# Inverting 32-wide instead of 16-wide diagonal blocks on VectorE, with two products fewer on TensorE, from the second block of tokens on

## The diff under test

From unit 4 on (`wide(n)`) VectorE inverts blocks of 32, in 31 steps of 128 columns instead of 15 of 64; the tiles for it lie in `swp`, which is free at that time, with 2 rows shuffled ahead instead of 4. The inverse is handed over at slot 35 instead of 29. TensorE goes from blocks of 32 to 64 with the first product (slot 36 instead of 32) and the second (slot 38 instead of 34), and the two products with `Q` fall away. Units 0 to 3 keep the blocks of 16. New masks are loaded, and a wait for `attn_ready` moves.

```diff
 HALVES = 4
-OCT = 16
-ROWS = 4
-YSTEPS = 4
-OSTEPS = 1 + 3 * (OCT - 1)
+WIDE_FROM = HEADS
+
+
+def wide(n):
+    return n >= WIDE_FROM
+
+
+def block_of(n):
+    return 32 if wide(n) else 16
+
+
+def rows_of(n):
+    return 2 if wide(n) else 4
+
+
+def block_steps(n):
+    return 1 + 3 * (block_of(n) - 1)
+
+
+def steps_done(n):
+    return sum(block_steps(q) for q in range(n))
+
+
+def y_done(n):
+    return sum(2 if wide(q) else 4 for q in range(n))
...
         consts = sb("consts", [P, 4, P])
-        lmask = sb("lmask", [P, 3, P])
-        octs = sb("octs", [P, 2 + ROWS, SUB * OCT])
+        lmask = sb("lmask", [P, 6, P])
+        eye_w = sb("eyew", [P, block_of(WIDE_FROM)])
         para = sb("para", [P, HEADS, PAR])
...
+        def block_tile(n, i):
+
+            width = SUB * block_of(n)
+            return swp[:, width * i:width * (i + 1)]
+
+        def in_blocks(n, x):
+            return x.rearrange("p (t j) -> p t j", j=block_of(n))
+
+        def inverse_of(n):
+            return in_blocks(n, bE[:, 0:SUB * block_of(n)])
 
         def block_step(n, i):
 
-            return OSTEPS * n + 1 + ROWS + 2 * i + min(i, OCT - 1 - ROWS)
-
-        def by_oct(ap):
-            return ap.rearrange("p (t b j) -> p t b j", t=SUB, j=OCT)
+            return steps_done(n) + 1 + rows_of(n) + 2 * i + min(i, block_of(n) - 1 - rows_of(n))
+
+        def by_block(n, ap):
+            return ap.rearrange("p (t b j) -> p t b j", t=SUB, j=block_of(n))
...
                     four(bF, yk, yq).then_inc(S["kk_out"], 1)
-                if s == 32:
+                if s == (36 if wide(n) else 32):
                     e.wait_ge(S["lvl_mask"], n + 1)
                     e.wait_ge(S["k_nat"], n + 1)
                     e.wait_ge(S["t_ready"], n + 1)
                     four(bE, Lm, T).then_inc(S["x_out"], 1)
-                if s == 34:
+                if s == (38 if wide(n) else 34):
                     e.wait_ge(S["x_ready"], 2 * n + 1)
                     e.wait_ge(S["u_first"], n + 1)
                     e.wait_ge(S["lt_ready"], n + 1)
@@ -632,10 +657,10 @@
                         m = e.matmul(sub(bB, t)[0:64, 64:128], sub(X, t)[64:128, 0:64], sub(U, t)[64:128, 64:128], start=True,
                                      stop=True)
                     m.then_inc(S["y_out"], 1)
-                if s == 36:
+                if s == 36 and not wide(n):
                     e.wait_ge(S["q_ready"], 2 * n + 1)
                     four(bB, X, Q).then_inc(S["y_out"], 1)
-                if s == 38:
+                if s == 38 and not wide(n):
                     e.wait_ge(S["q_ready"], 2 * n + 2)
                     e.wait_ge(S["attn_ready"], n + 1)
                     four(bF, X, Q).then_inc(S["y_out"], 1)
@@ -646,6 +671,7 @@
                     t = (s - 46) // 4
                     if t == 0:
                         e.wait_ge(S["u_next"], n + 1)
+                        e.wait_ge(S["attn_ready"], n + 1)
                     e.wait_ge(S["g_state"], SUB * n + t)
                     e.matmul(sub(bB, t), sub(yk, t), s_gdn(n), start=True, stop=True).then_inc(S["ks_out"], 1)
                     e.matmul(sub(bF, t), sub(yq, t), s_gdn(n), start=True, stop=True)
@@ -927,6 +953,8 @@
                     e.wait_ge(S["proj_evac"], UNIT * m + RK + 1)
                     e.wait_ge(S["rot_q"], m)
                     e.wait_ge(S["r_upd"], m)
+                    if m:
+                        e.wait_ge(S["u_first"], m)
                     e.activation(swp[0:64, :], pr[64:128, 0, :], ACT.Copy).then_inc(S["swap_k"], 1)
                     e.activation(swp[64:128, :], pr[0:64, 0, :], ACT.Copy).then_inc(S["swap_k"], 1)
                 if s == 44:
...
-                if s == 32:
+                if s == (36 if wide(n) else 32):
                     e.wait_ge(S["x_out"], 2 * n + 1)
                     e.activation(X, bE, ACT.Copy).then_inc(S["x_ready"], 1)
                 if s == 40:
-                    e.wait_ge(S["y_out"], YSTEPS * n + 3)
+                    e.wait_ge(S["y_out"], y_done(n + 1) - 1)
                     e.wait_ge(S["x_out"], 2 * n + 2)
                     e.activation(by_sub(X)[64:128, :, 0:64], by_sub(bE)[64:128, :, 0:64], ACT.Copy).then_inc(S["x_ready"], 1)
                 if s == 32:
...
 
-                    e.stream_shuffle(octs[:, 2 + i % ROWS, :], octs[:, 0, :], [OCT * (q // OCT) + i for q in range(32)]).then_inc(
-                        S["oct_steps"], 1)
+                    width = block_of(n)
+                    e.stream_shuffle(block_tile(n, 2 + i % rows_of(n)), block_tile(n, 0),
+                                     [width * (q // width) + i for q in range(32)]).then_inc(S["oct_steps"], 1)
 
                 if s == 8 and n % HEADS == 0:
                     e.wait_ge(S["gc_exp"], n // HEADS + 1)
@@ -1343,37 +1372,42 @@
                     e.wait_ge(S["kk_out"], n + 1)
                     e.wait_ge(S["beta_d"], n + 1)
                     e.tensor_tensor(LT, bB, bD, ALU.mult).then_inc(S["lt_ready"], 1)
+                inverse, part = inverse_of(n), in_blocks(n, block_tile(n, 1))
                 if s == 19:
                     e.wait_ge(S["oct_masked"], n + 1)
-                    e.tensor_reduce(near, by_oct(Lm).rearrange("p t b j -> p t j b"), AX.X, ALU.add).then_inc(S["oct_steps"], 1)
-                    e.wait_ge(S["oct_steps"], OSTEPS * n + 1)
-                    for i in range(ROWS):
+                    e.wait_ge(S["r_upd"], n + 1)
+                    e.tensor_reduce(in_blocks(n, block_tile(n, 0)), by_block(n, Lm).rearrange("p t b j -> p t j b"), AX.X,
+                                    ALU.add).then_inc(S["oct_steps"], 1)
+                    e.wait_ge(S["oct_steps"], steps_done(n) + 1)
+                    for i in range(rows_of(n)):
                         row_of_block(i)
                 for i in (2 * (s - 20), 2 * (s - 20) + 1):
-                    if not (20 <= s < 28 and i < OCT - 1):
+                    if not 0 <= i < block_of(n) - 1:
                         continue
-                    if n == 0 and i == 0:
-                        e.wait_ge(S["eye8_ready"], 1)
+                    if i == 0 and n in (0, WIDE_FROM):
+                        e.wait_ge(S["eye8_ready"], 2)
                     if i == 0:
                         e.wait_ge(S["k_nat"], n + 1)
-                    before = inv8 if i else eye8.unsqueeze(1).to_broadcast([P, SUB, OCT])
+                    eye = eye_w[:, :] if wide(n) else eye8
+                    before = inverse if i else eye.unsqueeze(1).to_broadcast([P, SUB, block_of(n)])
                     e.wait_ge(S["oct_steps"], block_step(n, i - 1) + 2 if i else block_step(n, 0))
-                    e.tensor_tensor(part8, near_row(i), before[:, :, i:i + 1].to_broadcast([P, SUB, OCT]),
-                                    ALU.mult).then_inc(S["oct_steps"], 1)
+                    e.tensor_tensor(part, in_blocks(n, block_tile(n, 2 + i % rows_of(n))),
+                                    before[:, :, i:i + 1].to_broadcast([P, SUB, block_of(n)]), ALU.mult).then_inc(S["oct_steps"], 1)
                     e.wait_ge(S["oct_steps"], block_step(n, i) + 1)
-                    e.tensor_tensor(inv8, before, part8, ALU.add).then_inc(S["oct_steps"], 1)
-                    if i + ROWS < OCT - 1:
-                        row_of_block(i + ROWS)
-                if s == 29:
-                    e.wait_ge(S["oct_steps"], OSTEPS * (n + 1))
-                    e.tensor_tensor(by_oct(U), inv8.unsqueeze(2).to_broadcast([P, SUB, P // OCT, OCT]),
-                                    lmask[:, 1, :].rearrange("p (b j) -> p b j", j=OCT).unsqueeze(1).to_broadcast(
-                                        [P, SUB, P // OCT, OCT]), ALU.mult).then_inc(S["u_first"], 1)
+                    e.tensor_tensor(inverse, before, part, ALU.add).then_inc(S["oct_steps"], 1)
+                    if i + rows_of(n) < block_of(n) - 1:
+                        row_of_block(i + rows_of(n))
+                if s == (35 if wide(n) else 29):
+                    whole = [P, SUB, P // block_of(n), block_of(n)]
+                    e.wait_ge(S["oct_steps"], steps_done(n + 1))
+                    e.tensor_tensor(by_block(n, U), inverse.unsqueeze(2).to_broadcast(whole),
+                                    lmask[:, 4 if wide(n) else 1, :].rearrange("p (b j) -> p b j", j=block_of(n)).unsqueeze(
+                                        1).to_broadcast(whole), ALU.mult).then_inc(S["u_first"], 1)
                     e.wait_ge(S["u_first"], n + 1)
                     e.transpose(T, U).then_inc(S["t_ready"], 1)
-                if s in (34, 36):
+                if s in (34, 36) and not wide(n):
                     at = (s - 34) // 2
-                    e.wait_ge(S["y_out"], YSTEPS * n + at + 1)
+                    e.wait_ge(S["y_out"], y_done(n) + at + 1)
                     e.wait_ge(S["u_first"], n + 1)
                     if at == 0:
```

(34 more changed lines are left out.)

## What the kernel has to compute

```python
CHUNK = 64
kk = jnp.einsum("bhncd,bhnsd->bhncs", k, k)
lower = jnp.where(strict, beta[..., :, None] * kk * decay, 0.0)
a_mat = jnp.broadcast_to(eye, lower.shape) + lower
sol = lax.linalg.triangular_solve(a_mat, rhs, left_side=True, lower=True, unit_diagonal=True)
u, w = sol[..., :dv], sol[..., dv:]
```

## Baseline

| | us |
|---|---|
| median of 3 runs | 2733.97 (2733.09 to 2736.82) |
| profiled execution, its own time | 2730.9 |
| its span | 2729.1 |
| TensorE busy | 2664.8 (98%), 13088 instructions |
| VectorE busy | 1455.1 (53%), 2935 instructions |
| ScalarE busy | 1057.0 (39%) |
| GpSimd busy | 1619.6 (59%) |

### One profiled run, no edit

The page is one execution under the profiler, slowest core; times in us unless marked ns, Lnnn a source line. Parts: engine busy times, 40 slices in busy tenths (PEclk is TensorE's granted clock), DMA queues, the critical chain, the costliest instruction groups (busy, mean ns, idle before and its releaser), DMA issues.

```text
span 2729.1 us, 36096 instructions
## 1 busy us (share of the span) xinstructions
PE 2664.8 (98%) x13088; PEld 2214.6 (81%) x13088; DVE 1455.1 (53%) x2935; ACT 1057.0 (39%) x1831; POOL 1619.6 (59%) x1244
## 2 busy tenths in 40 slices
PE   5999999999999999999999999999999999999998
PEld 4788888888887878888887888888888888888886
DVE  5877776555567465645456445663535453322223
ACT  3533333353434333533345324353333333443332
POOL 3755555475666655665556656575555566765653
PEclk9999999999999999999999999999999999999999
DMA  7333454333343234222332323422222224232232
GB/s 281 113 133 128 158 184 156 125 114 105 97 153 102 97 97 143 89 93 83 107 117 96 105 78 116 143 85 89 89 89 85 90 85 143 93 101 93 95 130 85
DMA packets 98240, 311.49 MB, mean 114 GB/s; under 512 B 11536, under 2 KB 11664, under 8 KB 95888
## 3 DMA queue, kind: packets, MB, share of 16 engines
q1 hardware_dynamic: 67248, 246.79, 27.1%
q10 hardware_dynamic: 30816, 62.40, 7.0%
HBM read 285.03 MB, written 24.12 MB: 113 GB/s over the span
## 4 chain that ended last, share of the span: by engine, by line
PE 85%; DVE 8%; issue 3%; DMA 1%; ACT 1%; POOL 1%; ACTq 0%; SPq 0%; DVEq 0%; POOLq 0%
PE acc L516 25%; PE acc L518 25%; PE acc L517 24%; PE pm L551 5%; PE pm L556 1%; DVE mixing L1251 1%; DMA mixing<-in_ada_w 1%; DVE x L1543 1%; PE pm L655 1%; PE pm L606 1%; PE pm L650 1%; PE pm L665 1%; DVE mixing L1293 1%; PE pm L666 0%; PE pm L651 0%
## 5 line engine op out<-in xcount | busy, mean ns | idle before, releaser
L1711 POOL TENSOR_TENSOR w<-raw,w 128x512 fp32r<-128x512 f32 x832 | 1113.0, 1340 | 927.3 <-ACT w L762 924.7
L762 ACT ACTIVATE w<-raw 128x512 fp32r<-128x512 f32 x832 | 522.1, 628 | 752.2 <-PE acc L518 677.8
L516 PE MATMUL acc<-mT,w 128*128 128x512 f32 x1536 | 621.5, 405 | 7.3 <-DVE mT L1605 3.3
L518 PE MATMUL acc<-mT,w 128*128 128x512 f32 x1536 | 601.2, 391 | 0.0
L517 PE MATMUL acc<-mT,w 128*128 128x512 f32 x1536 | 599.9, 391 | 0.0
L516 PE MATMUL acc<-hid,w 128*128 128x512 f32 x864 | 348.1, 403 | 2.2 <-DVE ffs L1503 1.4
L516 PEld LDWEIGHTS acc<-mT,w 128*128 128x128 f32 x1536 | 290.1, 189 | 66.9 <-issue 5.0
L518 PEld LDWEIGHTS acc<-mT,w 128*128 128x128 f32 x1536 | 289.1, 188 | 62.7
L518 PE MATMUL acc<-hid,w 128*128 128x512 f32 x864 | 337.4, 391 | 0.0
L517 PE MATMUL acc<-hid,w 128*128 128x512 f32 x864 | 336.7, 390 | 0.0
L517 PEld LDWEIGHTS acc<-mT,w 128*128 128x128 f32 x1536 | 290.4, 189 | 54.8 <-issue 1.0
(11 more groups left out here) (239 smaller groups left out, 3558.3 us busy)
## 6 DMA issues: line engine op xcount, KB each, us to landing
raw<-in_w_all SPq DMA_DIRECT2D x416, 512.0 KB, 3.5
ada_late<-in_ada_w SPq DMA_DIRECT2D x32, 512.0 KB, 5.4
xr<-in_xT ACTq DMA_DIRECT2D x48, 256.0 KB, 4.0
mixing<-in_ada_w SPq DMA_DIRECT2D x8, 1024.0 KB, 9.9
proj_kept<-ffs ACTq DMA_DIRECT2D x32, 256.0 KB, 2.2
out<-io ACTq DMA_DIRECT2D x32, 256.0 KB, 2.5
mixed_kept<-mixing ACTq DMA_DIRECT2D x28, 256.0 KB, 2.0
xr<-mixed_kept ACTq DMA_DIRECT2D x28, 256.0 KB, 2.8
```

The source lines that it names most:

```text
L516: e.matmul(bank, whi, x[:, 0, :], start=first, stop=False)
L518: m = e.matmul(bank, wlo, x[:, 0, :], start=False, stop=last)
L762: e.activation(w2[:, 0, local % HALVES, :], raw[:, tile % NRAW, local % 2 * NT:(local % 2 + 1) * NT], ACT.Copy).then_inc(S["w_hi"], 1)
L1711: e.tensor_tensor(w2[:, 1, local % HALVES, :], raw[:, tile % NRAW, local % 2 * NT:(local % 2 + 1) * NT], w2[:, 0, local % HALVES, :].bitca ...
```

## Forecast, written ahead of the run

TensorE was taken to bound the kernel where the change acts: 2734 - 19.4 (removed products) + 18.7 (stops in three units) + 9 (other nine units) = 2742 us, range 2718 to 2762 us.

## On the chip

Slower: a run takes 1.3% more time than it did.

The changed kernel takes 2768.82 us (median of 4, 2765.91 to 2772.67) against 2733.94 us before: a ratio of 1.0127 (95% interval 1.0115 to 1.0140), 34.9 us slower. The forecast was 2742 us, in a range up to 2762 us.

A forecast was written before the change was run, and what follows sets the result against it.

The forecast's parts named there:

- the three units with the least idle time: Units with 7.6, 4.7 and 7.1 us idle on VectorE: TensorE stands still at least 5.1, 8.0, 5.6 us, 18.7 together.
- the other nine: Remaining changed units: just enough room on VectorE, but waits in program order cost an estimated 1 us each, 9 us.
- Direction and mechanism: 12.7 us more VectorE work per unit between slots 19 and 36 makes the inverse late; slower, chance 0.53.
- The gain: Two products fewer in each of 12 later units: 24 of 0.81 us on TensorE's path give back 19.4 us.
- The price of a wide step: VectorE's recurrence: a step of three operations grows from 0.53 us at 64 columns to an estimated 0.72 us.

## Afterwards

### Why the prediction was wrong

The changed kernel is 34.9 us slower because VectorE, with the longer recurrence in its program, hands over the 32-wide inverse too late, and some accumulators and row sums with it: TensorE waits 23.4 us for the inverse and 12.6 us for those two (1.7 before). In all it stands still for 38.5 us more than before (64.3 to 102.8 us of span without work), and works 18.9 us longer at the lower clock behind those stops (2663.7 us busy, against 2644.8 us for the same multiplications with the narrow recurrence). Against both stands a gain of about 20 us. 38.5 + 18.9 - 20.0 = 37.4 us is the difference of the two profiled spans (2729.1 and 2766.5); it is their split into idle and busy time, no separate proof. Of the 38.5 us, 19.3 lie in the three units with the least idle time on VectorE and 17.0 in the other nine. The idle time differs a little between executions by itself: with the products left out alone it is 71.7 us and not 64.3, and 4.5 of these 7.4 us lie in the first 500 us, which the change doesn't touch.

That the slower multiplication is the clock can be estimated from the clock alone: the mean granted clock of the profiled executions is 0.988 in the changed kernel and 0.994 with the narrow recurrence and the products left out. As an estimate, (1 - clock) x span is the full-speed time lost: 33.2 and 16.3 us, 16.9 us more, beside the 18.9 of the busy times. In the kernel with three steps in a slot the same estimate gives 25.7 us more, beside 25.8.

- **Direction and mechanism: right.** The forecast was that the longer recurrence would not fit into VectorE's idle time before the first product on TensorE, and that this would eat the gain. With the recurrence cut to 15 of its 31 steps, tiles, slots and products as in the changed kernel, the time is 2716.4 us, and TensorE's busy time is 2646.9 us.
- **The gain, 24 products of 0.81 us, 19.4 us: right.** With the products left out and the narrow recurrence kept, TensorE's busy time fell by 20.0 us and the time by 16.7 us, to 2717.5.
- **The price of a wide step, 0.53 + 3 x 0.064 = 0.72 us: right.** The trace has 0.72 us between two steps (690.50 to 691.22).
- **The three units with the least idle time, 5.1 + 8.0 + 5.6 = 18.7 us: right as a sum.** Measured are 6.6, 6.3 and 6.4 us, 19.3 in all. The parts fit less well, so the closeness is partly luck. 31 x 0.72 - 15 x 0.53 is 14.4 us and not 14.1, which would have made the added work 13.0 us and the sum 19.6; VectorE's busy time in the three stretches grew by only 11.2, 10.7 and 10.4 us, 1.3 to 1.7 us of each stretch stayed unused by it, and TensorE comes to slot 36 earlier than before, since the two products of slots 32 and 34 (0.81 us each) now lie at 36 and behind.
- **The other nine units, 1 us each, 9 us: mis-sized.** In them TensorE stands still for 17.0 us more than before (17.9 against 0.9), in waits of mostly 1.9 to 2.0 us, three for the inverse (units 9, 13 and 14) and three for row sums (units 4, 8 and 12), and one of 3.2 us for the inverse in unit 10. They were taken to have just enough room. The trace before has 11.9 to 12.2 us of idle time in three of them, less than the 12.7 us of added work, and 13.6 to 29.0 us in the six others, of which only one (16.5 us) came through without a stop. That the rest lies between operations that wait for TensorE, where VectorE can't work ahead, fits the waits but no run isolates it. This term had no row behind it.
- **The step that failed is a term that the sum did not have: the clock.** The forecast priced a stop of TensorE at its own length. The trace shows the work behind it at half rate: 2.04 us instead of 1.05 for the first product after a stop of 6.6 us, and a granted clock of 0.57 to 0.81 over the eight or so microseconds behind the waits of the three fullest units. It adds 18.9 us, as much as the three stops together had been priced at. With 18.9 us for the clock and 17.0 in place of 9 the sum would have been 2769 us, and 2768.8 was measured. That it is so close is luck too: with the products left out alone the time fell by 16.7 us and not by the 19.4 of the sum.

That the two costs belong together is shown from two sides. With half of the steps both go: no wait for the inverse is left, and TensorE's busy time is within 2.1 us of that of the narrow recurrence. With only the three fullest units put back to the narrow recurrence the time is 2745.8 us, 23.0 us better than the full change although six products return, and in the profiled execution (2742.5 us) the slower multiplication is down from 18.9 to 7.8 us. That in those three units it is the amount of work and not the order of the steps is shown, for one other order, by packing three steps into a slot: 2796.0 us, with 20.2 us of standing still in the same three units, now at accumulators and row sums.

### What to carry to other kernels

Before work is moved from the engine that sets the time to one that is "half idle", take the idle time of that engine in the very stage up to the handover, unit by unit, and count as free only what doesn't lie between waits in its program order: with 12.7 us of work to add, units with 13.6 to 14.1 us idle still stopped TensorE for about 2 us each. Price a stop of a TensorE that runs at full clock above its own length: here 38.5 us of stops came with 18.9 us of slower multiplication. Among TensorE's busy times that cost doesn't show as such, since they were the same before and after (2664.8 and 2663.7 us) with 192 multiplications fewer. Leaving out the three fullest of twelve units won back 23.0 of 34.9 us, but not all: the kernel was still 0.5% slower than before, since the other units paid too.

### What the runs showed of the hardware

The cost of a short stop of TensorE isn't set by its length alone. Two waits of 1.95 us on the same line of the changed kernel, in units 4 and 8, had different clocks behind them:

```profile
1142.00:1150.00 8.00, 6.05 (x24) 4.70 (x23) 7.79 (x33) 1.84 (x4) 2.25 (x2) 0.79 0.22 65
552.00:560.00 8.00, 7.70 (x36) 6.18 (x37) 7.75 (x32) 1.45 (x3) 3.60 (x3) 1.00 0.37 126
```

The first of these stretches holds the stop itself; from the end of the wait on, 1144.3 to 1152.3 us, the clock is 0.79 as well. Over the 8 us behind the wait for a row sum in unit 12 (1.98 us) it is 0.57, and behind the three waits of 1.9 to 2.0 us for the inverse, in units 9, 13 and 14, it is 1.00. What makes the difference was not tried.

VectorE's operations grow by (299 - 232) / 64 = 1.05 ns a column between the 64- and the 128-column addition into PSUM (means of 232 and 299 ns). A step of three operations that depend on each other grows likewise, from 0.53 us at 64 columns to 0.72 us at twice that, 0.19 us for 3 x 64 columns. The Trainium skill, "Vector Engine (DVE) Microarchitecture Reference", 5.2 Measured stream behaviour on trn2, gives 1.0417 ns a column for built-in operations on integer streams; the float32 additions of this trace agree (1.05).
